# A tile's routing moved into the stage of its queries, in a two-block network with product-key experts

**Profiler page.** One profiled execution on the slowest core, in us unless ns is written; L12 is line 12 of the kernel. 1 busy time (PEld: TensorE's weight loads), 2 busy tenths in 40 slices (PEclk: granted clock), 3 DMA queues, 4 the chain that ended last, 5 costly groups with the idle time before them and its releaser, 6 DMA issues.

```text
span 3490.9 us, 46954 instructions
## 1 busy us (share of the span) xinstructions
PE 2602.3 (75%) x19064; PEld 2188.7 (63%) x19064; DVE 2134.8 (61%) x3904; ACT 1088.5 (31%) x1575; POOL 1165.9 (33%) x1040
## 2 busy tenths in 40 slices
PE   7999889999888867988779999888886200233354
PEld 7999789989878867877779877676574000000010
DVE  5555556545557699978878767664446788444300
ACT  4444444443452333433344434343132000000000
POOL 0000000000000001454435665433514677777675
PEclk9999999999999988999889999999987555555577
DMA  5555345544543645989789999887967879999898
GB/s 177 175 163 158 117 157 162 190 155 158 164 140 113 201 131 187 361 295 332 271 319 399 406 402 379 321 325 260 342 210 256 328 248 371 380 409 408 340 407 354
DMA packets 262518, 931.28 MB, mean 267 GB/s; under 512 B 31968, under 2 KB 33664, under 8 KB 261792
## 3 DMA queue, kind: packets, MB, share of 16 engines
q0 software_dynamic: 149184, 543.23, 41.0%
q1 hardware_dynamic: 113120, 385.07, 32.8%
HBM read 906.02 MB, written 22.15 MB: 266 GB/s over the span
## 4 chain that ended last, share of the span: by engine, by line
PE 48%; DVE 19%; POOL 15%; DMA 8%; issue 7%; ACT 3%; SPq 0%; DVEq 0%; ACTq 0%
PE PS L565 10%; PE PS L567 10%; PE PS L566 10%; POOL US L2035 4%; DMA US<-in_peer_u,IDX 4%; POOL RAW L2024 4%; DVE WL L1368 4%; POOL US L2024 3%; PE PS L620 3%; PE PS L585 3%; PE PS L586 3%; PE PS L587 3%; DVE US L1403 3%; PE PS L722 2%; DMA US<-in_peer_v,IDXT 2%
## 5 line engine op out<-in xcount | busy, mean ns | idle before, releaser
L2024 POOL DMA_INDIRECT US<-in_peer_u,IDX x360 | 452.1, 1256 | 1815.8 <-DVE GW L1511 1312.5
L565 PE MATMUL PS<-XH,WH 128*128 128x256 f32 (+1 forms) x3136 | 908.0, 290 | 67.4 <-DVE WL L1368 45.3
L567 PE MATMUL PS<-XH,WL 128*128 128x256 f32 (+1 forms) x3136 | 897.9, 286 | 0.0
L566 PE MATMUL PS<-XL,WH 128*128 128x256 f32 (+1 forms) x3136 | 897.8, 286 | 0.0
L1368 DVE TENSOR_TENSOR WL<-RAW,WH 128x1024 fp32r<-128x1024 f32 x604 | 727.1, 1220 | 126.4 <-ACT WH L952 125.0
L952 ACT ACTIVATE WH<-RAW 128x1024 fp32r<-128x1024 f32 x616 | 640.6, 1051 | 435.1 <-PE PS L587 225.2
L565 PEld LDWEIGHTS PS<-XH,WH 128*128 128x128 f32 x3136 | 602.1, 192 | 110.5 <-issue 56.8
L567 PEld LDWEIGHTS PS<-XH,WL 128*128 128x128 f32 x3136 | 602.7, 192 | 0.0
L566 PEld LDWEIGHTS PS<-XL,WH 128*128 128x128 f32 x3136 | 600.9, 192 | 0.0
L2035 POOL DMA_INDIRECT US<-in_peer_v,IDXT x368 | 395.5, 1075 | 289.3 <-PE PS L620 152.1
L620 PE MATMUL PS<-US,BED 128*32 128x512 f32 x1472 | 231.7, 759 | 209.9 <-DMA US<-in_peer_v,IDXT 209.9
(11 more groups left out here) (287 smaller groups left out, 4212.7 us busy)
## 6 DMA issues: line engine op xcount, KB each, us to landing
RAW<-in_halves SPq DMA_DIRECT2D x616, 512.0 KB, 4.6
low<-WL SPq DMA_DIRECT2D x12, 512.0 KB, 6.3
WL<-low POOLq DMA_DIRECT2D x12, 512.0 KB, 4.7
US<-in_peer_v,IDXT POOLq DMA_INDIRECT x368, 7.3
US<-in_peer_u,IDX POOLq DMA_INDIRECT x360, 7.4
rows<-HW SPq DMA_DIRECT2D x10, 512.0 KB, 3.7
HW<-in_x SPq DMA_DIRECT2D x8, 512.0 KB, 7.0
DT<-in_decay SPq DMA_DIRECT2D x16, 256.0 KB, 6.3
```

Source lines behind the costliest of these rows:

```text
L565: mm(PS[:, i, 0:hi - lo], wh[:, k, cols], xh[:, k, lo:hi], start=k == 0, stop=False)
L566: mm(PS[:, i, 0:hi - lo], wh[:, k, cols], xl[:, k, lo:hi], start=False, stop=False)
L567: t = mm(PS[:, i, 0:hi - lo], wl[:, k, cols], xh[:, k, lo:hi], start=False, stop=k == nk - 1)
L2024: go(out=row_at(m), out_offset=None, in_=d["peer_u_2"], in_offset=bass.IndirectOffsetOnAxis(ap=IDX[:, gb % 2, n:n + 1], axis=0)).then_inc( ...
```

**Starting point.**

| what | value |
|---|---|
| time, median of 3 runs | 3497.76 us (3496.76 to 3500.21) |
| profiled execution's own time | 3492.33 us |
| its span | 3490.9 us |
| VectorE, TensorE, GpSimd busy | 61%, 75%, 33% of the span |
| DMA engines, slices 31 to 40 of 40 | 9, 9, 9, 6, 7, 9, 9, 8, 9, 8 tenths |
| moved in all | 931.28 MB, mean 267 GB/s |

**Task.**

```python
def block(xb):
    q = (xb @ w_q).reshape(PEER_BLOCK, PEER_HEADS, 2, PEER_HALF)
    s = jnp.einsum('thpd,hpnd->thpn', q, sub_keys).astype(jnp.float32)
    s_top, i_top = lax.top_k(s, PEER_TOPK)
    cand = s_top[:, :, 0, :, None] + s_top[:, :, 1, None, :]
    cand_idx = i_top[:, :, 0, :, None] * PEER_N_KEYS + i_top[:, :, 1, None, :]
    cand = cand.reshape(PEER_BLOCK, PEER_HEADS, PEER_TOPK * PEER_TOPK)
    ...
    best, pos = lax.top_k(cand, PEER_TOPK)
    expert = jnp.take_along_axis(cand_idx, pos, axis=-1)
    g = jax.nn.softmax(best, axis=-1)
    act = jax.nn.gelu(jnp.einsum('td,thkd->thk', xb, u[expert]), approximate=False)
    return jnp.einsum('thk,thkd->td', (g * act).astype(xb.dtype), v[expert])
```

**Modification.** The third tile's routing is cut by heads. In the last stage of queries, VectorE now does for each head the top 16 of both key halves together with the second top 16 of the head before it, and the candidates of that head; behind head 5 and head 6 it looks up the key numbers of heads 0 to 3 and writes their 64 columns of IDX. What is left of that tile's routing in STEPS is the last head, the lookup of heads 4 to 7 and the weights. Rows 256 to 319 wait for the first half of the indices only, have no bound on how far ahead they are issued but their buffer, and those in buffers that no row held before may be issued from the step behind BESIDE. Six rows are placed between the parts left of the third tile, and the tokens beside the fourth tile's routing are set two parts apart. Of two gathers that may be issued from the same step, the row comes first. The parts of the other tiles are the same operations as before, in functions of a range of heads.

```diff
--- before.py
+++ after.py
@@ -32,10 +32,14 @@
 TOKENS_COST = 1.8
 BESIDE_TOKENS = 50
 STRIP = 32
+HALF_TILE = 64
 
 
 def route_parts(gb):
 
+    if gb == 2:
+        return [("route", gb, part, ROUTE_COST) for part in (("last", 0), ("eq", 0), ("eq", 1), ("eq", 2), ("eq", 3),
+                                                             ("weights", 0))]
     parts = [(("late", g), ROUTE_COST) for g in range(8)] if gb == 3 else []
     parts.append((("cand", 0), ROUTE_COST))
     parts += [(("top", h), 2 * ROUTE_COST) for h in range(0, 8, 2)]
@@ -70,13 +74,19 @@
     steps += [act[1], tokens[30], weigh[1], tokens[31], turn[1]] + tokens[32:BESIDE_TOKENS]
     beside = len(steps)
     n = BESIDE_TOKENS
+    m = 256
     for k, part in enumerate(route_parts(2)):
         steps += [part, tokens[n]] + ([finish[0]] if k == 1 else []) + ([close[0]] if k == 3 else [])
+        if k % 2 == 0:
+            steps += rows[m:m + 2]
+            m += 2
         n += 1
     for k, part in enumerate(route_parts(3)):
-        steps += [part] + rows[256 + 2 * k:258 + 2 * k] + tokens[n:n + 1 if n < 64 else n]
-        n = min(n + 1, 64)
-    m = 256 + 2 * len(route_parts(3))
+        steps += [part] + rows[m:m + 2]
+        if k % 2 == 0 and n < 64:
+            steps.append(tokens[n])
+            n += 1
+        m += 2
     steps += both(rows[m:386], tokens[n:64]) + [finish[1], close[1]]
     for gb in (2, 3):
         r = min(128 * gb + 130, 512)
@@ -121,24 +131,35 @@
 SET, SET_BEFORE = sets_in_turn()
 
 
+def indexed_at(m):
+
+
+    if m // 128 == 2:
+        return BESIDE if m % 128 < HALF_TILE else STEPS.index(("route", 2, ("eq", 3), ROUTE_COST))
+    return ROUTED[m // 128]
+
+
 def issue_order():
+
 
 
     place = {(kind, n): s for s, (kind, n, _, _) in enumerate(STEPS) if kind != "route"}
     out = []
     for s, (kind, n, _, _) in enumerate(STEPS):
         if kind == "row":
-            made, before, ahead = ROUTED[n // 128], ("row", row_before(n) if n >= NSLOT else -1), 4
+            made, before, ahead = indexed_at(n), ("row", row_before(n) if n >= NSLOT else -1), 4
+            if 0 <= n - LATE_ROW < HALF_TILE:
+                ahead = NSLOT + NRAW
         elif kind == "tokens":
             made, before, ahead = place["turn", n // 32], SET_BEFORE[kind, n] or ("none", 0), 9
             if before[0] == "finish":
                 before = ("close", before[1])
         else:
             continue
-        if before[1] is None or before == ("none", 0) and SET[kind, n] > 1:
+        if before[1] is None and n >= LATE_ROW + NSLOT or before == ("none", 0) and SET[kind, n] > 1:
             made = BESIDE
         out.append((max(s - ahead, made + 1, place.get(before, -1) + 1), kind, n))
-    return sorted(out, key=lambda issue: issue[0])
+    return sorted(out, key=lambda issue: issue[:2])
 
 
 ISSUES = issue_order()
@@ -1458,56 +1479,104 @@
                 after_own()
                 top16([(src[:, n, :], vals[:, n, :], idx[:, n, :]) for n in (2 * h, 2 * h + 1)])
 
+            def heads_of(gb, a, b):
+
+                src, tv, ti, tf, bv8, bp = top_of[gb % 2]
+                of_two, of_all = slice(2 * a, 2 * b), slice(16 * a, 16 * b)
+                cand = src[:, of_two, :].rearrange("p (h two) n -> p h (two n)", two=2)
+                tv4, tf4 = (t[:, of_two, :].rearrange("p (h two) n -> p h two n", two=2) for t in (tv, tf))
+                return cand, tv4, tf4, of_two, of_all
+
+            def candidates(gb, a, b):
+
+                cand, tv4, tf4, of_two, _ = heads_of(gb, a, b)
+                ti, tf = top_of[gb % 2][2:4]
+                after_own()
+                e.tensor_copy(tf[:, of_two, :], ti[:, of_two, :]).then_inc(*step.by())
+                e.tensor_tensor(cand.rearrange("p h (i j) -> p h i j", i=16),
+                                tv4[:, :, 0, :].unsqueeze(3).broadcast_to([128, b - a, 16, 16]),
+                                tv4[:, :, 1, :].unsqueeze(2).broadcast_to([128, b - a, 16, 16]), ALU.add).then_inc(
+                                    *step.by())
+
+            def top_of_head(gb, h):
+                bv8, bp = top_of[gb % 2][4:6]
+                return heads_of(gb, h, h + 1)[0][:, 0, :], bv8[:, h, :], bp[:, h, :]
+
+            def lookup(gb, k, a, b):
+
+                cand, _, tf4, _, of_all = heads_of(gb, a, b)
+                bp = top_of[gb % 2][5]
+                n = 16 * (b - a)
+                eq = cand.rearrange("p h (k a) -> p h k a", k=16)
+                eq2 = cand.rearrange("p h n -> p (h n)").rearrange("p (hk a) -> p hk a", a=16)
+                after_own()
+                if k == 0:
+                    flat_bp = bp[:, a:b, :].rearrange("p h k -> p (h k)")
+                    e.tensor_scalar(BI[:, 0, of_all], flat_bp, 4, None, ALU.logical_shift_right).then_inc(*step.by())
+                    e.tensor_scalar(BI[:, 1, of_all], flat_bp, 15, None, ALU.bitwise_and).then_inc(*step.by())
+                    after_own()
+                    e.tensor_copy(BF[:, :, of_all], BI[:, :, of_all]).then_inc(*step.by())
+                    after_own()
+                if k % 2 == 0:
+                    dve.wait_ge(*dma("iota_in").at())
+                    e.tensor_tensor(eq2, BF[:, k // 2, of_all].unsqueeze(2).broadcast_to([128, n, 16]),
+                                    IO[:, :].unsqueeze(1).broadcast_to([128, n, 16]), ALU.is_equal).then_inc(
+                                        *step.by())
+                else:
+                    e.tensor_tensor(eq, eq, tf4[:, :, k // 2, :].unsqueeze(2).broadcast_to([128, b - a, 16, 16]),
+                                    ALU.mult).then_inc(*step.by())
+                    after_own()
+                    e.tensor_reduce(EF[:, k // 2, of_all], eq2, AX.X, ALU.add).then_inc(*step.by())
+
+            def indices(gb, a, b):
+                of_all = slice(16 * a, 16 * b)
+                after_own()
+                if gb > 1:
+                    dve.wait_ge(*sig("tile_weighed").at(gb - 2))
+                    dve.wait_ge(*sig("dot_done").at(128 * gb - 129))
+                e.scalar_tensor_tensor(out=EF[:, 0, of_all], in0=EF[:, 0, of_all], scalar=128.0, in1=EF[:, 1, of_all],
+                                       op0=ALU.mult, op1=ALU.add).then_inc(*step.by())
+                after_own()
+                e.tensor_copy(IDX[:, gb % 2, of_all], EF[:, 0, of_all]).then_inc(*sig("indexed").by(gb, b))
+
+            def early(h):
+
+                src, vals, idx = top_of[0][0:3]
+                dve.wait_ge(*sig("sc_done").at(1, h, 0))
+                after_own()
+                top16([(src[:, n, :], vals[:, n, :], idx[:, n, :]) for n in (2 * h, 2 * h + 1)]
+                      + ([top_of_head(2, h - 1)] if h > 0 else []))
+                candidates(2, h, h + 1)
+                if h == 5:
+                    lookup(2, 0, 0, 4)
+                    lookup(2, 1, 0, 4)
+                elif h == 6:
+                    lookup(2, 2, 0, 4)
+                    lookup(2, 3, 0, 4)
+                    indices(2, 0, 4)
+
             def route(gb, part, k):
-                src, tv, ti, tf, bv8, bp = top_of[gb % 2]
-                cand = src[:, :, :].rearrange("p (h two) n -> p h (two n)", two=2)
-                tv4 = tv[:, :, :].rearrange("p (h two) n -> p h two n", two=2)
-                tf4 = tf[:, :, :].rearrange("p (h two) n -> p h two n", two=2)
-                flat = src[:, :, :].rearrange("p a b -> p (a b)")
-                eq = flat.rearrange("p (h k a) -> p h k a", h=8, k=16)
-                eq2 = flat.rearrange("p (hk a) -> p hk a", a=16)
                 if part == "late":
                     top_keys(gb // 2, 1, k)
                 elif part == "cand":
-                    after_own()
-                    e.tensor_copy(tf[:, :, :], ti[:, :, :]).then_inc(*step.by())
-                    e.tensor_tensor(cand.rearrange("p h (i j) -> p h i j", i=16),
-                                    tv4[:, :, 0, :].unsqueeze(3).broadcast_to([128, 8, 16, 16]),
-                                    tv4[:, :, 1, :].unsqueeze(2).broadcast_to([128, 8, 16, 16]), ALU.add).then_inc(
-                                        *step.by())
+                    candidates(gb, 0, 8)
                 elif part == "top":
                     after_own()
-                    top16([(cand[:, k + q, :], bv8[:, k + q, :], bp[:, k + q, :]) for q in range(2)])
-                elif part == "eq" and k % 2 == 0:
-                    flat_bp = bp[:, :, :].rearrange("p h k -> p (h k)")
-                    if k == 0:
-                        after_own()
-                        e.tensor_scalar(BI[:, 0, :], flat_bp, 4, None, ALU.logical_shift_right).then_inc(*step.by())
-                        e.tensor_scalar(BI[:, 1, :], flat_bp, 15, None, ALU.bitwise_and).then_inc(*step.by())
-                        after_own()
-                        e.tensor_copy(BF[:, :, :], BI[:, :, :]).then_inc(*step.by())
```

(34 more changed lines are left out.)

**Effect.** The kernel now needs 0.73% less time.

The kernel takes 3468.81 us (median of 6 runs, 3464.98 to 3474.44) against 3497.26 us before in the same comparison (6 runs, 3482.86 to 3500.21). The ratio is 0.9927, with a 95% interval from 0.9908 to 0.9947, so 18 to 32 us were gained. The profiled execution took 3474.44 us, the longest of its six, with a span of 3473.0 us.

A forecast was written before the change was run, and what follows sets the result against it. Behind the tiled products, near 2660 us, the prediction took keeping the DMA engines full with gathers to set the end. 30 us regained, less 6 in GpSimd's queue and 5 left short, made 19 us gained: 3478 us, range 3462 to 3493.

The forecast's parts named there:

- 30 us to win: From 2760 to 2840 us, fourth tile's routing and third tile's dots hold row buffers; 30 us of gathering are lost.
- 6 lost in GpSimd's queue: GpSimd takes its queue in order, rows now ahead of tokens: 6 us of DMA idle.
- 5 left over: The denser mix of rows, tokens and fourth tile's routing still leaves the DMA short, some 5 us.
- the 24 us of routing taken out of the serial stretch: Behind the products: second top-16 15 us, candidates 2.3 us, half of six lookup passes 7 us; moved beside the last products.
- the early rows: Third tile's first 64 rows requested early into ten free buffers; dots start inside its remaining routing, filling VectorE's wait.
- The first indices: The first half of the indices needs head 6's scores, so half the rows come some 10 us behind the products.
- The room beside the last products: While the last products run, VectorE has room for the moved work; DMA engines are two thirds idle (0.34).
- The other side: GpSimd's wait holds back V gathers, VectorE's passes the products, 10 us each: 3508 us; slower by over 0.2%: chance 0.08.

The follow-up runs named there:

- the dense kernel: The change with a token beside each part of the fourth tile's routing again, not every second: 3489.6 us, ratio 0.9986 [0.997, 1.0001] to the kernel before.

**Why the prediction was right, and the reason it gave for it was not.**

**The time.** Forecast were 3478 us, 3462 to 3493, and faster by over 0.2% with 0.83. Measured were 3468.81 us and a ratio of 0.9927 [0.9908, 0.9947]: 28 us gained by the medians where 19 were forecast. The number is in part luck: in the sum, 30 us to win, 6 lost in GpSimd's queue and 5 left over, each term came out larger (39.5, 9.8 and 13.7 us of lost bandwidth), and a further 8.9 us came from two stretches for which it had no term.

**Where the time was: right.** The prediction put the loss at the stretch in which the fourth tile is routed, where VectorE was busy throughout and the DMA engines at 0.49 to 0.72, and counted 30 us. Taken as lost bandwidth, the 80 us from 100 us behind the last product on lost 39.5 us before and 13.7 us after. That is 25.8 us of the 26.9 us by which the rest of the kernel became shorter in the profiled executions; in the other stretches 9.8 us lost and 8.9 us won nearly cancel. The reason given, that the routing and the dots hold the row buffers, was right as well: GpSimd waited 30 us there for buffers until their dots were done, and no longer does.

**What closes it: wrong.** The prediction named the 24 us of routing taken out of the serial stretch, together with the early rows. Of the 24 us only 12.2 were done before the last product. With the routing moved and nothing else, the kernel took 3492.45 us, gained 0.25% [0.11, 0.38] and that stretch still lost 32 us. With moved routing and early rows, but one token beside each of the first eight parts of the fourth tile's routing, it took 3489.6 us, gained 0.14% [-0.01, 0.30] and lost 26.8 us there. The main cause of the outcome is the order: the change puts the eight tokens (groups of four gathers of V) that are left beside every second part of the fourth tile's routing, and undoing that one condition takes back all of the gain but 0 to 10 us of the 25 (ratio 0.9986 in place of 0.9927).

**How the order does it.** A token brings four gathers and no work for VectorE; a row brings one gather and a dot of 1.2 us. In the dense order the tokens come first. While they run the DMA is full (with the routing moved, 403 and 410 GB/s in the 60 us ahead of the fourth tile's routing, and 410 in the change), the rows stand behind and between them in GpSimd's one queue, and VectorE waits: busy 36.5 us of 60, against 48.2 in the change. When the tokens are used up, VectorE has the rest of the routing and the dots before it: from 2793 to 2833 us of the dense kernel it is busy for 9.5 to 10 of each 10 us, GpSimd waits for the buffers that its dots free, and the DMA share is 0.48 to 0.59. Over the 80 us the DMA runs at 272 GB/s against 339. Spacing the tokens moves nothing off either engine. It lets VectorE work while the DMA is full, and leaves transfers that need no dot for the time in which VectorE is the slower. The prediction speaks of the mix of rows, tokens and routing only where it counts what is still lost, "a little short, some 5 us", and not as the source of the gain.

**Why order alone is not enough.** Spacing the tokens in the kernel before closed most of the same stretch (15 to 17 us lost in place of 39.5), with no routing moved, and yet gained only 0.34% [0.17, 0.52] (3482.29 us) and, with the work that ends the first tile's result kept in its place, 0.30% [0.16, 0.44] (3482.3 us). In the first 100 us behind the products it lost 28 and 25 us, where the change lost 18 and the kernel before 12. Fewer V gathers stand there, and rows can't start until the third tile has indices. That is what the rest of the change is for: with the half tile undone, and the routing moved and the tokens spaced, the ratio was 0.9957 [0.9937, 0.9976], so the early rows are worth some 10 us by the medians (3480.1 and 3468.8 us), though the two intervals overlap. What moved routing adds without early rows, 0.9957 against 0.9966 and 0.997, is not resolved. The early indices of heads 0 to 3 can't be had without it. The parts don't add up: 0.25% for the moved routing alone and 0.30 to 0.34% for the order alone stand against 0.73% for the whole, and without the order the early rows show no gain (0.14% with them, 0.25% without).

**The term for GpSimd's queue: right in kind, too small.** Counted were 6 us of idle DMA, because the rows stand ahead of the tokens and wait for the first indices. The first indices came 14.3 us behind the last product, where "some 10 us" had been counted. GpSimd waited 26.8 us for them in all, and the 40 us behind the products lost 17.9 us in place of 8.1: 9.8 us. It cost less than it shows: with two tokens put ahead of the first rows, that stretch lost 7.4 us less and the next 60 us lost 7.1 us more, and the median was 3467.8 us.

**The room beside the last products: right.** VectorE went from 0.41 to 0.62 busy in the 58 us of the query stage, and the stage lost 31.8 us of transfer in both kernels. The products weren't held up.

**The other side**, 10 us lost in the queue and 10 more from products held up, 3508 us: its first half came (9.8 us), and its second not at all.

Left open: through what the early rows are worth 10 us. In single profiled executions they account for 5.8 us (872.4 against 866.6 us from the transposes on), spread over several stretches. In the kernel whose rows wait for the whole tile, GpSimd stands 19.3 us before a buffer whose store has not ended; with the work ahead of that store placed earlier it still stood 15.3 us, and the time stayed (3480.5 us). Two parts of the change were never undone alone: that of two gathers the row comes first, and that rows may enter unused buffers from the end of the products on.

**What to carry to other kernels.**

When two engines in turn limit a stretch, look at the order of the work before its amount: the one that is full first and idle later, beside one that waits first and is full later, is cured by mixing the items that load only one with those that load both. Undo a change one part at a time: here the part with the most code brought 0.25% by itself, and one condition on a counter decided whether the whole brought 0.73 or 0.14%. The parts' gains need not add up. In a queue served in order, ask of each entry what it waits for and what stands behind it ready to go, and then whether the time it loses isn't given back where another engine limits.

**What the runs showed of the hardware.**

One core's gathers of 512 KB ran at 408 to 409 GB/s over stretches of 100 us (409 from 3000 to 3100 us in both kernels, 408 before and 409 after from 3100 to 3200), each gather reading 128 rows of 4 KB from scattered places. The Trainium skill, page DMA: Bandwidth & Descriptors, section Measured, gives 341 GB/s for a single transfer of 1 MB and 425 GB/s for 16 MB, with the other core of the pair idle. These streams lie between the two, near the second, though each gather is small. They are many transfers in flight at once, so the figures are not of the same thing.

GpSimd's gathers go out in order, and one that waits holds back those behind it: 26.8 us before the first indices, 25.5 us and 19.3 us before a buffer whose store had not ended. The Trainium skill, page TensorE: Matmul & The Clock Gate, says in the specification table at its head that GpSimd's queue is strictly first in, first out; these waits agree with it.

The same instructions up to the query stage took from 2594.7 to 2609.1 us in the profiled executions of the nine kernels. Two single profiles of this program can differ by 14 us ahead of the place of the change, which is why the stages above are counted from one event.
